# Moving the block sums of the hidden rows from GpSimd to VectorE, storing each pair of rows before the next weight load, and a four-deep ring for the gate weights

**Profile.** The page is one execution under the profiler, slowest core; times in us unless marked ns, Lnnn a source line. Parts: engine busy times, 40 slices in busy tenths (PEclk is TensorE's granted clock), DMA queues, the critical chain, the costliest instruction groups (busy, mean ns, idle before and its releaser), DMA issues.

```text
span 2772.6 us, 45427 instructions
## 1 busy us (share of the span) xinstructions
PE 2650.1 (96%) x16628; PEld 2360.2 (85%) x16628; DVE 1735.6 (63%) x2512; ACT 1144.9 (41%) x2330; POOL 972.0 (35%) x896
## 2 busy tenths in 40 slices
PE   6989999899998999999999999999989999999998
PEld 4978877789997899999788887888889999888886
DVE  4577677655565853334898986223673444688886
ACT  3365555445553432232454444223342232354452
POOL 1122012056661234444244543000135444334444
PEclk8999999999999999999999999999999999999999
DMA  6244333322243334344634367124534333644446
GB/s 240 81 154 162 123 138 131 128 81 73 68 157 122 122 111 144 133 138 138 212 130 152 125 188 207 31 76 131 166 102 145 133 133 133 210 130 155 135 142 129
DMA packets 238062, 375.12 MB, mean 135 GB/s; under 512 B 18932, under 2 KB 182932, under 8 KB 234584
## 3 DMA queue, kind: packets, MB, share of 16 engines
q1 hardware_dynamic: 234408, 360.23, 39.1%
q0 software_dynamic: 3504, 12.91, 2.3%
HBM read 276.60 MB, written 96.48 MB: 135 GB/s over the span
## 4 chain that ended last, share of the span: by engine, by line
PE 54%; issue 7%; DVE 4%; POOL 2%; DMA 1%; ACT 1%; POOLq 0%; DVEq 0%; SPq 0%; ACTq 0%
PE psum L110 18%; PE psum L111 18%; PE psum L112 18%; PE psum L3592 1%; DVE half_h_lo L3063 1%; DMA half_s0r_raw<-scratch_hid_sums 0%; DMA scratch_x_mid<-half_acc 0%; DVE half_acc L3234 0%; POOL half_small L2891 0%; DMA half_m<-scratch_mixT 0%; PE psum L3603 0%; DVE half_w1r_raw L3179 0%; ACT half_tmp L2704 0%; PE psum L3563 0%; DVE half_w0r_raw L3179 0%
## 5 line engine op out<-in xcount | busy, mean ns | idle before, releaser
L2942 POOL TENSOR_TENSOR half_acc<-half_acc,half_tmp 128x512 f32<-128x512 f32 x174 | 293.3, 1700 | 347.7 <-ACT half_tmp L2704 278.0
L2704 ACT ACTIVATE half_tmp<-psum 128x512 f32<-128x512 f32 x174 | 104.0, 598 | 299.3 <-PE psum L112 299.1
L3234 DVE TENSOR_TENSOR half_acc<-half_acc,psum 128x512 f32<-128x512 f32 x240 | 160.5, 679 | 70.8 <-PE psum L112 52.2
L3108 DVE TENSOR_TENSOR half_piece<-psum,half_snap_p 128x576 f32<-128x576 f32 (+1 forms) x34 | 24.5, 721 | 270.5 <-PE psum L112 270.5
L2920 POOL TENSOR_TENSOR half_piece<-half_piece 128x512 f32<-128x512 f32 x32 | 41.4, 1294 | 403.0 <-DVE half_piece L3116 403.0
L2597 ACT ACTIVATE half_snap_u<-psum 128x288 f32<-128x288 f32 x128 | 52.6, 411 | 286.6 <-PE psum L112 286.6
L110 PE MATMUL psum<-half_h_hi,half_w0q_hi 128*128 128x288 f32 x512 | 152.3, 297 | 7.2 <-DVE half_h_lo L3063 6.0
L110 PE MATMUL psum<-half_h_hi,half_w1q_hi 128*128 128x288 f32 x512 | 151.7, 296 | 1.6 <-DVE half_w1q_lo L3089 1.6
L111 PE MATMUL psum<-half_h_lo,half_w0q_hi 128*128 128x288 f32 x512 | 151.2, 295 | 0.0
L111 PE MATMUL psum<-half_h_lo,half_w1q_hi 128*128 128x288 f32 x512 | 151.0, 295 | 0.0
L112 PE MATMUL psum<-half_h_hi,half_w0q_lo 128*128 128x288 f32 x512 | 150.8, 295 | 0.0
(11 more groups left out here) (742 smaller groups left out, 9076.0 us busy)
## 6 DMA issues: line engine op xcount, KB each, us to landing
scratch_hid<-half_piece SPq DMA_DIRECT2D x64, 576.0 KB, 4.0
patt_mod_w<-in_ada_w_ffn SPq DMA_DIRECT2D x32, 768.0 KB
half_w0q_raw<-in_w SPq DMA_DIRECT2D x24, 1024.0 KB, 5.0
half_w1q_raw<-in_w SPq DMA_DIRECT2D x24, 1024.0 KB, 5.0
scratch_hid_sums<-half_sum SPq DMA_DIRECT2D x96, 256.0 KB, 2.8
patt_mod_w<-in_ada_w_att SPq DMA_DIRECT2D x16, 1024.0 KB, 5.0
half_s0q_raw<-scratch_hid SPq DMA_DIRECT2D x22, 512.0 KB
half_s1q_raw<-scratch_hid SPq DMA_DIRECT2D x22, 512.0 KB, 4.0
```

The costliest lines, as they stand in the source:

```text
L2704: act.activation(out, psum[:, o_bank_of(product, j), :], ACT.Copy).then_inc(a.c.taken, 1)
L2942: pool.tensor_tensor(part, part, snapshot(a, n, m), ALU.add).then_inc(a.c.added, 1 if i % SLABS else 3)
L3108: dve.tensor_tensor(a.piece[i.par][f_][:, cols, side, :], psum[:, b:b + len(grps), 0:GN], snap[:, cols, :], ALU.add).then_inc(a.c.hid_read, 1)
L3234: dve.tensor_tensor(part, part, of, ALU.add).then_inc(a.c.read, 1)
```

**Starting point.**

- time, median of 3 runs: 2770.36 us (2765.44 to 2774.31)
- profiled execution: 2774.31 us, span 2772.6 us
- busy share of the span: PE, DVE, ACT, POOL: 96%, 63%, 41%, 35%
- mean granted clock of PE: 0.983
- one first-layer weight load (1024 KB), from issue to landing: 5.0 us
- one 128x512 float32 sum on POOL, on DVE (L3181, undisturbed): 1.29 us, 0.69 us
- DVE waits between its square and the read of C11, inside a step: 9.51 to 9.61 us
- largest total of PE's waits on one line of DVE in the MLP and gate stages: 10.0 us (L3063)

**Reference program.**

```python
def sq_relu_ffn(h, w1, w2):
    return jnp.square(jax.nn.relu(h @ w1)) @ w2

def chunk_mlp_mixer(h, idx, p):
    z = jax.nn.gelu(h @ p['w_in'])          # 1024 -> 2 x 1024
    u, v = jnp.split(z, 2, axis=-1)
    v = rmsnorm(v, p['g_v'])
    g = sgu_mix(u.reshape(shp), v.reshape(shp), p['w_s'], p['b_s'], idx).reshape(B, T, SGU_WIDTH)
    return g @ p['w_o'], v

for i in range(DEPTH):                      # DEPTH = 2
    ...                                     # mixer: attention (i = 0), chunk_mlp_mixer (i = 1)
    f_p = sq_relu_ffn(modulated_norm(x_p, norm2_g[i], sh2_p, sc2_p), ffn_w1[i], ffn_w2[i])
    x_p = x_p + gt2_p[:, None, :] * f_p
```

**Patch.** Three parts. The block sums of the hidden rows (five instructions for each pair) go from POOL to DVE, behind the two squares. In SP's program for the hidden stage the stores of a pair are now issued before the weight load that used to stand ahead of them: before, the order was load for pair 2, stores of pair 0, load for pair 3, stores of pair 1; now it is stores of pair 0, load for pair 2, stores of pair 1, load for pair 3. The gate's weight loads from the fifth on wait until the tile four places ahead is split, the last four are issued behind the small loads of the gate's constants, and the splits, squares and additions around the end of the first layer's output stage are placed anew.

```diff
             def hidden_steps(a):
+                store_pair(a, Pair(a, 0))
                 with sp.Fori(0, FFS // 2 - 1) as m:
-                    for before, i in ((Pair(a, 0, m), Pair(a, 1, m)), (Pair(a, 1, m), Pair(a, 2, m))):
+                    for i in (Pair(a, 1, m), Pair(a, 2, m)):
                         sp.wait_ge(a.c.hid_ready, i.count(UNITS))
                         load_w1(a, i, 1)
-                        store_pair(a, before)
+                        store_pair(a, i)
                 i = Pair(a, FFS - 1)
                 sp.wait_ge(a.c.hid_ready, i.count(UNITS))
                 slab = SLABS * a.layer
                 load_w2(a, slab, 0)
-                store_pair(a, Pair(a, FFS - 2))
...
             def load_w(n):
                 half, k = n // KT, n % KT
-                if n >= KT:
-                    sp.wait_ge(g.w_ready, n - KT + 1)
+                if n >= 4:
+                    sp.wait_ge(g.w_ready, n - 3)
                 sp.dma_start(g.raw[half][k][:], io["cm_w_in"][k, :, (1 - half) * D:(2 - half) * D]
-                             ).then_inc(g.raw_in[k], 16)
+                             ).then_inc(g.raw_in[n % 4], 16)
...
-            for n in range(6, 2 * KT):
+            for n in range(6, 12):
                 load_w(n)
...
             wait_stored(a)
-            load_gate_x(2)
             sp.dma_start(g.ws[:, 0], io["w_sT"]).then_inc(g.ws_in, 16)
...
+            load_w(12)
+            load_w(13)
+            load_gate_x(2)
+            load_w(14)
+            load_w(15)
...
 # POOL, hidden stage
                 with pool.Fori(0, FFS // 2 - 1) as m:
-                    block_sums(a, Pair(a, 0, m))
                     w1_sums(a, Pair(a, 1, m), 1)
-                    block_sums(a, Pair(a, 1, m))
                     w1_sums(a, Pair(a, 2, m), 1)
-                block_sums(a, Pair(a, FFS - 2))
-                block_sums(a, Pair(a, FFS - 1))
...
 # POOL, output stage of the first layer
                     last = i % SLABS == LAST
-                    if last:
-                        extra(j, 0)
                     if i % SLABS:
                         add(a, n, 1)
                         add(a, n, 0)
                     if last:
+                        extra(j, 0)
+                    add(a, n, 2)
+                    if last:
                         extra(j, 1)
-                    add(a, n, 2)
...
 # DVE
+            def block_sums(a, i):
+                dve.wait_ge(a.c.sq_ready, i.count(2, 2))
+                dve.wait_ge(a.c.sums_stored, i.count(64, 1))
+                ...
+                dve.tensor_tensor(x21, x21, x11, ALU.subtract).then_inc(a.c.sum_ready, 1)
+                dve.wait_ge(a.c.sum_ready, i.count(N_SUM, 1))
+                dve.tensor_tensor(s2, x21, x22, ALU.add).then_inc(a.c.sum_ready, 1)
+                dve.wait_ge(a.c.sum_ready, i.count(N_SUM, 2))
+                dve.tensor_tensor(s1, s2, x11, ALU.add).then_inc(a.c.sum_ready, 1)
+                dve.tensor_tensor(s4, x12, s2, ALU.subtract).then_inc(a.c.sum_ready, 1)
+                dve.tensor_tensor(a.sum8[:], flat[0][:, SEQ:], flat[1][:, SEQ:], ALU.add).then_inc(a.c.sum_ready, 1)
+
             def finish_rows(a, i):
                 square(a, i, 1)
                 square(a, i, 0)
+                block_sums(a, i)
...
 # DVE, gate work at the end of the first layer's output stage
-                if j == 3 and place == 0:
+                if j == 3 and place < 2:
+                    gate_norm(place)
+                if j == 3 and place == 1:
                     split_w(2)
-                    gate_norm(0)
-                    gate_norm(1)
-                if j == 3 and place == 1:
+                if j == 3 and place == 2:
+                    gate_hT(0)
                     split_w(3)
-                    gate_hT(0)
                     gate_hT(1)
-                if j == 3 and place == 2:
-                    split_w(4)
...
 # PE, first gate products
-            for k0, k1 in ((0, 3), (3, 5), (5, KT)):
+            for k0, k1 in ((0, EARLY), (EARLY, KT)):      # EARLY = 5
```

More of the change, by code:

```diff
@@ L2158, in __init__ @@
         self.bs = small[:, 13:].rearrange("p (a g) -> p a g", a=2)
-        self.raw_in, self.x_in = ph.sems("gate_raw_in", KT), ph.sems("gate_x_in", 3)
+        self.raw_in, self.x_in = ph.sems("gate_raw_in", 4), ph.sems("gate_x_in", 3)
         def sem(name):
@@ L2773, in split_w @@
             def split_w(n):
+                act.wait_ge(g.raw_in[n % 4], 16 * (n // 4 + 1))
                 half, k = n // KT, n % KT
-                act.wait_ge(g.raw_in[k], 16 * (half + 1))
                 act.activation(g.w_hi[half][k][:], g.raw[half][k][:], ACT.Copy).then_inc(g.w_hi_ready, 1)
@@ L2824, in edge @@
             def edge(j, place):
[L2825 to L2829, removed]
+                if (j, place) in ((1, 2), (2, 1), (2, 2)):
+                    split_w(((1, 2), (2, 1), (2, 2)).index((j, place)))
+                if j == 3 and place < 2:
+                    gate_squares(place)
             project_steps(first, 2)
             output_steps(first, edge)
+            split_w(3)
+            split_w(4)
             gate_hT(0)
@@ L2911, in w1_sums @@
                 pool.tensor_tensor(s4, q[:, A12, :], s2, ALU.subtract).then_inc(a.c.w1_sum, 1)
[L2913 to L2926, removed]
             def h_t3(a, part):
@@ L3116, in square @@
                 dve.scalar_tensor_tensor(x, x, 0.0, x, ALU.max, ALU.mult).then_inc(a.c.sq_ready, 1)
+            def block_sums(a, i):
+                dve.wait_ge(a.c.sq_ready, i.count(2, 2))
+                dve.wait_ge(a.c.sums_stored, i.count(64, 1))
+                flat = [a.piece[i.par][f_][:].rearrange("p a b n -> p (a b n)") for f_ in range(2)]
+                x11, x12, x21, x22 = (flat[f_][:, 0:SEQ].rearrange("p (j s n) -> p j s n", s=2, n=P)[:, :, side, :]
+                                      for side in range(2) for f_ in range(2))
+                s1, s2, s4 = (a.sums[s][:] for s in (S1, S2, S4))
+                dve.tensor_tensor(x21, x21, x11, ALU.subtract).then_inc(a.c.sum_ready, 1)
[5 more added lines that the diff above has]
+                dve.tensor_tensor(a.sum8[:], flat[0][:, SEQ:], flat[1][:, SEQ:], ALU.add).then_inc(a.c.sum_ready, 1)
             def finish_rows(a, i):
@@ L3271, in output_steps @@
                     read(a, n, C22)
+                    if fresh and j == 0:
+                        block_sums(a, Pair(a, FFS - 1))
                     if more:
@@ L3375, in edge @@
                     split_w(place)
-                if j == 3 and place == 0:
+                if j == 3 and place < 2:
+                    gate_norm(place)
+                if j == 3 and place == 1:
                     split_w(2)
-                    gate_norm(0)
-                    gate_norm(1)
-                if j == 3 and place == 1:
+                if j == 3 and place == 2:
+                    gate_hT(0)
                     split_w(3)
-                    gate_hT(0)
                     gate_hT(1)
-                if j == 3 and place == 2:
-                    split_w(4)
             project_steps(first, 2)
             output_steps(first, edge)
-            for n in range(5, 2 * KT):
+            for n in range(4, 2 * KT):
                 split_w(n)
@@ L3609, in _ @@
             output_steps(first, gate_T)
+            EARLY = 5
             pe.wait_ge(first.c.read, read_done(LAST * PAIRS + 3, C21))
-            for k0, k1 in ((0, 3), (3, 5), (5, KT)):
+            for k0, k1 in ((0, EARLY), (EARLY, KT)):
                 for n in range(2):
```

**Outcome.** Change in run time: +5.6%.

| | before | after |
|---|---|---|
| time, median | 2768.94 us (4 runs) | 2922.28 us (2920.67 to 2926.9, 4 runs) |
| span of the profiled execution | 2772.6 us | 2916.7 us |
| busy share PE, DVE, ACT, POOL | 96%, 63%, 41%, 35% | 92%, 62%, 39%, 27% |
| mean granted clock | 0.983 | 0.976 |

The changed kernel is slower: the ratio is 1.0555, with a 95% interval of 1.0533 to 1.0576. In the profiled executions, 341.9 us and 341.8 us lie between DVE's first and last square of hidden rows before in the two layers, and 415.3 us and 412.5 us after, 144 us more in the two together. From the start of the last slab of the first layer's output stage to the second layer's first square, a stretch that holds the gate stage, the time rose from 429.0 us to 434.8 us.

The account below looks back on a forecast made before the run. PE was taken to bound the hidden loop, busy in all of 282 us at full clock. The terms sum as 2770 + 101 + 30 + 10, near 2911 us, between 2868 and 2962.

Parts of the forecast that it names:

- some 3 us of sums: Hidden loop: four block sums of 0.69 us and a small one fit in DVE's idle 9.5 us behind the squares.
- The chain of one step: Hidden loop: load 9 us late delays POOL's sums, DVE's C22 read and P3; PE idles 3.6 us per step, 101 us.
- The term for the clock: Hidden loop: gap ahead of P3 lowers the granted clock, 1.5 us lost where this happens, about 30 us added.
- The gate stage was put at zero: Gate stage: its ring and late last loads cost some 3 us and win back as much.
- The late first load of the output weights: Output weights: their first load is late too, about 5 us for each layer, 10 in the sum.

**Why the prediction was right, and which of its terms were off.**

**The main cause.** The forecast was 2911 us, from a chain: in each step of the hidden loop (one pair of blocks of the hidden width) the next pair's weights are loaded late, and VectorE's read of PSUM that the step's last product waits for (the read of C22) stands behind their splitting. The kernel took 2922.3 us against 2768.9 us. The main cause is the order of SyncE's program: with the load alone put back ahead of the stores the changed kernel took 2775.0 us, and with the order alone changed the kernel before took 2984.0 us. In the first of these SyncE asks for the weights at the start of a step of 22.4 us; in the changed kernel it asks 9.7 us into it on average, as it first waits for the squares and block sums of the previous pair, which are made in this step.

**The block sums cost DVE nothing.** The prediction said that some 3 us of sums fit into 9.5 us of idle time on VectorE. Moved alone, they gave 2766.9 us, a ratio of 0.999 (0.998 to 1.0). Nor did relieving GpSimd bring anything, as TensorE was busy in all of the loop before. In the changed kernel the move even softened the loss, since quicker sums let the load go out 2.8 us earlier in the step (at 9.7 us instead of 12.5 us): 2922.3 us with all three parts, 2984.0 us with the new order alone.

**The chain of one step** was right in its order and short by about 1 us. Forecast and measured (averages over 26 steps, 13 in each layer, all but the first and the last step of a layer):

| part | forecast | measured |
|---|---|---|
| start of the step to the issue of the load | 9.2 us | 9.7 us |
| issue to GpSimd's first sum of the weights | 5.0 us | 5.3 us |
| GpSimd's four sums | 5.3 us | 5.2 us |
| VectorE's low part and read of C22 | 3.1 us | 3.0 us |
| last product, up to the next step's start | 3.2 us | 3.55 us, and 5.0 us in 7 steps |
| step | 25.9 us | 27.3 us |

SyncE needed about 0.2 us from the last sum to the first store of sums, and 0.3 us or, at the loop's edge, 0.5 us from the last store to the load, which the forecast had left out. From issue to first use the load took 4.9 to 5.9 us; no run shows what makes it vary. And the last product was counted without the time from the read's end to its first matmul and from its last matmul to the next read. The forecast had one step idle for 3.6 us (1191.3 less 1187.8 gives 3.5 us), 101 us in 28 steps; without the clock's share the measured steps are longer by about 4.55 us, 127 us in all, 26 us more than forecast.

One wait was missing from the forecast. It had TensorE idle once in a step, ahead of the last product; it idled twice, for about 1.75 us ahead of the product before it (22.8 us in 13 waits) and for 1.6 us ahead of the last one (21.0 us in 13 waits). The first wait is for ScalarE, which splits the same late weights ahead of a copy of a product from PSUM. It left the length of the step unchanged, since TensorE had to wait for VectorE's read afterwards all the same.

**The term for the clock was too large.** I added 30 us for matmuls at the lower clock behind the gaps. In 10 of the 28 steps the clock fell between the two gaps, where the slow matmuls only shortened the following wait for VectorE; in 8 it fell at the second gap, so that the last product was slow, and that step was 1.5 us longer, 12 us in all; in the other 10 it stayed full. The two kinds of step with a lower clock, each from its first gap to its last product (PE, PEld, DVE, ACT, POOL busy in the stretch, then the granted clock):

```profile
1223.00:1227.00 4.00, 3.73 (x20) 3.73 (x21) 1.10 (x1) 1.71 (x3) 2.70 (x3) 0.71 0.00 0
...
1247.00:1253.00 6.00, 4.57 (x35) 4.34 (x33) 0.55 (x1) 3.36 (x5) 5.10 (x4) 1.00 0.00 0
1255.00:1259.00 4.00, 3.54 (x15) 3.54 (x16) 2.07 (x2) 0.00 (x0) 0.00 (x0) 0.57 0.00 0
```

In the step of the first line the clock falls within the stretch (from 1225 to 1227 it is 0.50, or 1.2 GHz), while VectorE has not yet read C22 (it does so at 1228.1). In that of the two others it is full up to 1253 and low in the last product from 1255 on (0.57, a mixture of 1.2 and 2.4 GHz). The Trainium skill, "TensorE: Matmul & The Clock Gate", section "HAM oscillation — how this bites in real kernels", tells of a loop that waits in each turn and falls back to the lower clock each time. This trace agrees in part: with two waits in each step the clock fell in 18 of 28 steps (0.95 and 0.96 over the loops), and in 10 of these the slow matmuls cost nothing, since the path ran over the DMA, GpSimd and VectorE at that time. With the load between the stores, where no wait in the loop was longer than 0.9 us, the clock stayed at 1.00.

**The gate stage was put at zero and cost about 8 us.** With the block sums on VectorE and the load at the start of the step, the kernel took 2775.0 us with the gate part changed and 2766.9 us with the gate part as before, 8.1 us less (within some 4 us). TensorE (PE in the rows) waits in two places of the changed kernel's gate stage. The first wait, 4.8 us, ends at 1761.9; the profile names no releaser, but VectorE's split of the first transposed tile ends at 1761.8, and VectorE (DVE) now does it behind the scaling of two tiles and two reads of the last rows. The second is for gate weights, whose loads wait for the splitting of earlier ones. The waits of PE there (us in total, times, longest) and VectorE's order (start us, us):

```profile
PE psum L110 <- issue: 4.8, 1, 4.8
PE psum L110 <- DVE gate_w_lo L3350: 3.6, 2, 1.9
```

```profile
1757.08 2.35 DVE L3257 TENSOR_TENSOR half_acc<-half_acc,half_gate_prompt 128x1024 f32<-128x1024 f32 x2
1759.35 1.28 DVE L3246 TENSOR_TENSOR half_acc<-half_acc,psum 128x512 f32<-128x512 f32 x2
1760.55 1.28 DVE L3357 TENSOR_TENSOR gate_hT_lo<-psum,gate_hT_hi 128x512 fp32r<-128x512 f32 x2
```

The clock was lower there too: in the stretches 1680 to 1700 us and 1720 to 1740 us it was 0.83 and 0.74 with the gate part changed, and 1.00 and 0.91 with the gate part as before. The gate's parts were not tried one by one, so how the 8 us divide between the order on VectorE, the ring of four weights and the clock is not shown by a run.

**Why the total was near all the same.** The chain came out about 26 us longer and the gate 8 us dearer than forecast, and the clock about 18 us cheaper. The late first load of the output weights was priced at 10 us; the two layers' last steps became 2.6 us and 3.1 us longer, 5.7 us together. The sum was 11 us short. That it came so near is in part luck, as errors of both signs met.

**What to carry to other kernels.**

An engine that issues DMAs in program order is part of the pipeline: a store whose data is made late in this step holds back every prefetch behind it, though the two share no data. Count the prefetch from its real issue, through landing, preparation and whatever else the preparing engine must do afterwards in its own order (here a read of PSUM), and compare the sum with the step. As long as it fits nothing is lost, and behind that each us of delay costs about one (2.8 us of delay lengthened the step by 2.4 us here). When a sum of changes is slower, undo the order of one queue first: it is a cheap edit, and here it gave back 147 of 153 us.

**What the runs showed of the hardware that I had not expected.**

A 128x512 float32 sum on VectorE with both inputs in SBUF took 0.69 us alone and 1.78 us when a sum on GpSimd had just started, and a 128x128 one 1.38 us instead of 0.28 us. The Trainium skill, "SBUF — State Buffer", section "Who interferes with whom", says that a VectorE instruction with two SBUF inputs contends with a GpSimd instruction that reads SBUF, and that the order of issue decides who waits. The trace agrees: VectorE's sum started 0.34 us after GpSimd's, and grew by 1.09 us, most of GpSimd's remaining 1.23 us. GpSimd's sum took 1.57 us itself, instead of 1.29 us; it had started 0.42 us before an earlier sum on VectorE ended.

The same weight load took 5.1 us from issue to its first use when it went out at the step's start, 5.3 us behind all stores of a step, and 6.3 us when it went out just behind the stores of the rows and ahead of those of the sums. Going out 4.65 us earlier (5.05 us into the step instead of 9.7 us) thus brought its first use only 3.7 us forward. That the stores around it are the reason is likely, but no run moved them alone.
